# Windowed attention in a decoder block: scores folded into 128 columns, probabilities parted by GpSimd, output turns one unit later

**Profiler page.** One profiled execution on the slowest core, in us unless ns is written; L12 is line 12 of the kernel. 1 busy time (PEld: TensorE's weight loads), 2 busy tenths in 40 slices (PEclk: granted clock), 3 DMA queues, 4 the chain that ended last, 5 costly groups with the idle time before them and its releaser, 6 DMA issues.

```text
span 2307.3 us, 34028 instructions; the slowest of 8 cores (2304.6 to 2307.5 us)
## 1 busy us (share of the span) xinstructions
PE 2240.4 (97%) x12118; PEld 1066.3 (46%) x12118; DVE 1029.4 (45%) x1558; ACT 657.7 (29%) x1126; POOL 576.3 (25%) x630
## 2 busy tenths in 40 slices
PE   6999999999999999999999999999999999999996
PEld 3544445444555444444444444444444444444443
DVE  5558887887997111121232422322312312315535
ACT  5447555766777101101112000000000000002433
POOL 0220000111776111111143122021021121124665
PEclk9999999999999999999999999999999999999998
DMA  9653152433121544344484364444433344364503
GB/s 236 166 92 65 29 92 40 74 56 64 32 54 29 101 77 79 66 81 83 92 205 78 65 118 73 75 80 83 74 73 73 74 78 88 73 110 73 92 10 137
DMA packets 33797, 192.60 MB, mean 83 GB/s; under 512 B 3681, under 2 KB 5089, under 8 KB 13665
## 3 DMA queue, kind: packets, MB, share of 16 engines
q0 software_dynamic: 23360, 154.94, 37.9%
q1 hardware_dynamic: 9554, 34.18, 4.4%
q10 hardware_dynamic: 720, 1.31, 0.2%
HBM read 336.96 MB, written 8.39 MB: 150 GB/s over the span
## 4 chain that ended last, share of the span: by engine, by line
PE 89%; DVE 5%; ACT 2%; issue 2%; POOL 0%; DMA 0%; DVEq 0%; SPq 0%; ACTq 0%; POOLq 0%
PE pb L608 53%; PE pb L616 13%; PE pb L1007 13%; PE pb L795 2%; ACT arena L1134 1%; DVE arena L1421 1%; DVE arena L1548 1%; PE pair L713 1%; PE pb L653 1%; DVE arena L1564 1%; PE pb L1030 1%; DVE arena L1456 1%; PE pb L727 0%; PE pair L717 0%; PE pair L672 0%
## 5 line engine op out<-in xcount | busy, mean ns | idle before, releaser
L608 PE MATMUL pb<-arena 128*128 128x512 bf16 x5632 | 1222.8, 379 | 1.1 <-DVE arena L1554 0.7
L608 PEld LDWEIGHTS pb<-arena 128*128 128x128 bf16 x5632 | 550.8, 98 | 667.0 <-issue 4.6
L616 PE MATMUL pb<-arena 128*128 128x512 bf16 (+1 forms) x1760 | 391.6, 376 | 0.0
L1007 PE MATMUL pb<-arena 128*128 128x512 bf16 x1408 | 305.2, 379 | 0.3 <-DVE arena L1745 0.3
L1342 ACT ACTIVATE arena<-pb 128x512 f32<-128x512 f32 x88 | 52.3, 597 | 781.6 <-DVE pb L1724 781.6
L616 PEld LDWEIGHTS pb<-arena 128*128 128x128 bf16 x1760 | 165.4, 98 | 187.0 <-issue 4.4
L1707 DVE TENSOR_TENSOR arena<-pb,arena 128x512 f32<-128x512 f32 x224 | 154.8, 691 | 217.0 <-PE pb L1007 144.7
L1007 PEld LDWEIGHTS pb<-arena 128*128 128x128 bf16 x1408 | 137.7, 98 | 166.9 <-issue 1.3
L1724 DVE TENSOR_TENSOR pb<-pb,arena 128x512 f32<-128x512 f32 x120 | 83.9, 700 | 284.1 <-PE pb L608 270.0
L1456 DVE SCALAR_TENSOR_TENSOR arena<-arena 128x1024 f32<-128x1024 f32 x132 | 172.5, 1307 | 15.6 <-ACT arena L1118 9.8
L1745 DVE TENSOR_TENSOR arena<-pb,arena 128x512 bf16<-128x512 f32 x88 | 60.9, 692 | 244.7 <-PE pb L608 244.7
(11 more groups left out here) (222 smaller groups left out, 1921.3 us busy)
## 6 DMA issues: line engine op xcount, KB each, us to landing
arena<-w_in POOLq DMA_DIRECT2D x52, 1024.0 KB, 9.9
arena<-w_gate POOLq DMA_DIRECT2D x22, 1024.0 KB, 9.1
arena<-w_up POOLq DMA_DIRECT2D x22, 1024.0 KB, 9.1
arena<-w_down POOLq DMA_DIRECT2D x20, 1024.0 KB, 9.1
arena<-xr SPq DMA_DIRECT2D x8, 1024.0 KB, 12.8
arena<-xpr SPq DMA_DIRECT2D x8, 1024.0 KB, 12.7
arena<-w_ssd_br POOLq DMA_DIRECT2D x8, 1024.0 KB, 9.0
arena<-w_o POOLq DMA_DIRECT2D x8, 1024.0 KB, 13.7
```

The source lines that it names most:

```text
L608: ins = e.matmul(out=bk[:, 0:MW], lhsT=wb[:, k, cb * 128:(cb + 1) * 128], rhs=src[:, k, tg * MW:(tg + 1) * MW], start=(k == 0), stop=(k == ...
L616: ins = e.matmul(out=bk[:, 0:b - a], lhsT=wb[:, k, cb * 128:(cb + 1) * 128], rhs=src[:, k, a:b], start=(k == 0), stop=(k == KC - 1))
L1007: ins = e.matmul(out=bk[:, 0:MW], lhsT=wdn[cp][0][:, k, cb * 128:(cb + 1) * 128], rhs=ACTT[:, ring + k, tg * MW:(tg + 1) * MW], start=(k = ...
```

**Old kernel.**

- Time, median of 3 runs: 2310.51 us (2309.2 to 2312.06)
- Profiled execution's own time: 2309.83 us
- Its span on the slowest core: 2307.3 us on the page (cores 2304.6 to 2307.5)
- Granted clock of TensorE, per core: 0.995 to 0.996
- PE, busy: 2240.4 us (97%)
- DVE, busy: 1029.4 us (45%)
- ACT, busy: 657.7 us (29%)
- POOL, busy: 576.3 us (25%)
- Chain that ended last: PE 89%, DVE 5%, ACT 2%, issue 2%

**Task.**

```python
def sliding_window_sink_attention(q, k, v, sinks):      # blocks of 128 queries, 128 keys before and 128 own
    kw, vw = banded(k), banded(v)
    scores = jnp.einsum('bnqhgd,bnkhd->bnhgqk', qb, kw) * (HEAD_DIM ** -0.5)
    qi = jnp.arange(ATTN_BLOCK)[:, None] + ATTN_BLOCK
    kj = jnp.arange(2 * ATTN_BLOCK)[None, :]
    dist = qi - kj
    valid = (dist >= 0)[None] & (dist < WINDOW)[None] & (key_pos >= 0)      # WINDOW = 128
    scores = jnp.where(valid[None, :, None, None], scores, -jnp.inf)
    m = jnp.maximum(scores.max(axis=-1), sink)
    e = jnp.exp(scores - m[..., None])
    probs = e / (e.sum(axis=-1) + jnp.exp(sink - m))[..., None]
    out = jnp.einsum('bnhgqk,bnkhd->bnqhgd', probs, vw)
```

**Modification.** The scores' columns of the block before are written over those of the own block where k > q (a predicated copy in PSUM), so maxima, exponentials and turns work on 128 columns for each head in place of 256. The mask matmul stays for the first query block only. After the turn GpSimd parts the 128 columns into own and before with two selections, and the values wait for that. The rows of the exponents (`rows_of_a`) are copied two units ahead in place of one, and the outputs are turned at t+7 in place of t+6.

```diff
-        attE = [A.lo_alloc([128, 4, 256], BF16) for _ in range(2)]
+        attE = [A.lo_alloc([128, 4, 128], BF16) for _ in range(2)]
+        att_spare = [A.lo_alloc([128, 512], BF16) for _ in range(2)]
...
-        AT_TICK = {t + 6: n // 4 for t, n in SC_TICK.items() if n % 4 == 3}
+        AT_TICK = {t + 7: n // 4 for t, n in SC_TICK.items() if n % 4 == 3}
... TensorE: scores, probs_turned, values
-                    for hh in range(2):
-                        e.matmul(out=bk[:, hh * 512:(hh + 1) * 512], lhsT=identb, rhs=bc(maskb[0 if j else 1].unsqueeze(1), [128, 2, 256]), start=True, stop=False)
+                    if j == 0:
+                        for hh in range(2):
+                            e.matmul(out=bk[:, hh * 512:(hh + 1) * 512], lhsT=identb, rhs=bc(maskb[1].unsqueeze(1), [128, 2, 256]), start=True, stop=False)
...
-                                           rhs=KT[hs, b, j * 128:j * 128 + 256], start=False, stop=(i == 1))
+                                           rhs=KT[hs, b, j * 128:j * 128 + 256], start=(j > 0), stop=(j > 0 or i == 1))
...
-                    for kb in range(2):
-                        for i in range(4):
-                            ins = e.transpose(out=bk[:, (kb * 4 + i) * 128:(kb * 4 + i + 1) * 128], in_=attE[n % 2][:, i, kb * 128:(kb + 1) * 128], identity=identb)
+                    for i in range(4):
+                        ins = e.transpose(out=bk[:, i * 128:(i + 1) * 128], in_=attE[n % 2][:, i, :], identity=identb)
...
-                    e.wait_ge(s_paux_act, paux.freed(("pt", n)))
+                    e.wait_ge(s_pm, 2 * n + 2)
... ScalarE: exps, probs_copy
-                        ins = e.activation(out=attE[n % 2][:, i, :], in_=pair[:, i * 256:(i + 1) * 256], func=AF.Exp, scale=0.125, bias=a_[:, 1, i:i + 1])
+                        ins = e.activation(out=attE[n % 2][:, i, :], in_=pair[:, i * 256 + 128:(i + 1) * 256], func=AF.Exp, scale=0.125, bias=a_[:, 1, i:i + 1])
...
-                    e.activation(out=attP[n % 2], in_=paux.bank(key).bitcast(BF16).rearrange("p (i q) -> p i q", i=8), func=AF.Copy).then_inc(s_paux_act, 1)
+                    e.activation(out=attP[n % 2][:, 0:4, :], in_=paux.bank(key).bitcast(BF16)[:, 0:512].rearrange("p (i q) -> p i q", i=4), func=AF.Copy).then_inc(s_paux_act, 1)
... VectorE: maxima
-                    chain(e.tensor_reduce(out=a_[:, 0, :], in_=pair.rearrange("p (h k) -> p h k", h=4), axis=AX.X, op=ALU.max))
+                    before, own = (pair.rearrange("p (h z k) -> p h z k", h=4, z=2)[:, :, z, :] for z in range(2))
+                    chain(e.copy_predicated(out=own, mask=bc(maskb[0][:, 128:256].bitcast(U16).unsqueeze(1), [128, 4, 128]), data=before))
+                    chain(e.tensor_reduce(out=a_[:, 0, :], in_=own, axis=AX.X, op=ALU.max))
... GpSimd: new, called last in the unit of the turn (t+3)
+                def probs_parted(n):
+
+                    both, own = attP[n % 2][:, 0:4, :], attP[n % 2][:, 4:8, :]
+                    e.wait_ge(s_paux_act, paux.freed(("pt", n)))
+                    e.affine_select(out=own, in_=both, pattern=[[0, 4], [1, 128]], compare_op=ALU.is_ge, fill=nothing, base=0, channel_multiplier=-1).then_inc(s_pm, 1)
+                    e.wait_ge(s_pm, 2 * n + 1)
+                    e.affine_select(out=both, in_=both, pattern=[[0, 4], [-1, 128]], compare_op=ALU.is_gt, fill=nothing, base=0, channel_multiplier=1).then_inc(s_pm, 1)
...
+                    if t + 2 in LR_TICK:
+                        rows_of_a(LR_TICK[t + 2])
                     if t >= 12:
                         early_weights(t)
...
-                    if t + 1 in LR_TICK:
-                        rows_of_a(LR_TICK[t + 1])
...
+                    if t in PT_TICK:
+                        probs_parted(PT_TICK[t])
```

More of the change, by code:

```diff
@@ L9 @@
 BF16 = mybir.dt.bfloat16
+U16 = mybir.dt.uint16
 I32 = mybir.dt.int32
@@ L393, in build @@
         s_nm = sem("att_max")
+        s_pm = sem("probs_parted")
         s_ex = sem("att_exp")
@@ L1810, in rope_sum @@
                     e.tensor_tensor(out=dst, in0=r1[:, 0:ncols], in1=r2[:, 0:ncols], op=ALU.add).then_inc(s_rope, 1)
+                nothing = e.to_reg(0.0)
+                def probs_parted(n):
[4 more added lines that the diff above has]
+                    e.affine_select(out=both, in_=both, pattern=[[0, 4], [-1, 128]], compare_op=ALU.is_gt, fill=nothing, base=0, channel_multiplier=1).then_inc(s_pm, 1)
                 def row_heads(p, c):
```

**Forecast.** The prediction took TensorE to set the pace around the change. A 21 us gain less 13 us for the output turn's waits (14 us against some 1 us before) made it 8 us faster: 2303 us, range 2292 to 2317.

**After the run.** The edit cost 1.0% of the run time.

| | before | changed |
|---|---|---|
| Time, median | 2311.28 us (2309.2 to 2312.83) | 2337.77 us (2331.01 to 2677.08) |
| Ratio to before, 95% interval | | 1.0101 (1.0065 to 1.0136) |
| Span of a typical core | 2306.8 us | 2316.9 us |
| Profiled execution, its own time | 2309.83 us | 2344.25 us |
| DVE / POOL busy | 1029.4 / 576.3 us | 1038.9 / 641.6 us |

A forecast was written before the change was run, and what follows sets the result against it.

The forecast's parts named there:

- The price of VectorE's steps: VectorE, each unit: maxima fall from 1222 to about 610 ns, a 691 ns predicated copy comes ahead; 0.35 us added, 11 us over 32.
- The adverse case named in the prediction: Predicated copy on PSUM takes about twice 0.69 us, VectorE sets the last part's period, kernel ends near 2318 us; slower: 0.22.
- The gain of the fold: Whole kernel: 7.5 us from the last part, 10 us from units ahead, 4 us of idle time: 21 us.
- the work removed: TensorE, 100 to 820 us: 56 of 64 mask matmuls and half of 256 turns go, 17 us and 10 us at most.
- TensorE "keeps most of its saving": In the 17 units ahead of the last part, TensorE keeps most of the time saved: 10 us.
- TensorE sets the pace: Around the change, TensorE was taken as the engine that bounds the kernel; no separate size given.
- The idle time before the masks: TensorE's 13.2 us waiting for ScalarE's exponentials: about 5 us back as exponentials and copy are halved; 4 us in the sum.
- The dense last part: 15 units at the end, VectorE idle only 0.86 us a period: each shortens about 0.5 us, not 1.2 us; 7.5 us.
- GpSimd off the path: GpSimd's two selections cost about 1.04 us each; values come two units after the turns, so they delay nothing.
- The wait of the output turn: Output turn waits for the probabilities' copy: about 4 us in three of eight blocks, 2 us in a fourth, 14 us.

**Why the prediction was wrong: a wait that was seen but sized without the clock, and a gain that VectorE took back.**

(A typical core below is the median span over the cores whose mean granted clock was 0.986 or more. A unit is one projection of 16 matmuls, a piece the attention of 4 heads for one query block.)

Main cause: turning the outputs one unit later. The turned probabilities, the values and the turned outputs take two banks of PSUM in turn, each claim waiting until the claim two before it has been read out. In its new place the outputs' turn needs the bank that the probabilities' turn of the same unit has just filled, so TensorE stands idle until ScalarE has copied them: 18.7 us in four places, and its granted clock falls to 0.50 behind the longest. With the turn put back one unit the changed kernel's typical core fell from 2316.9 to 2301.1 us; with the late turn alone, and nothing folded, the kernel before went from 2306.8 to 2331.1 us for a typical core, ratio 1.0098, beside 1.0101 for the whole change. With the turn put back the ratio was 0.9996 (0.996 to 1.0033).

The prediction said 2303 us, 8 us faster, with a range of 2292 to 2317 us; the ratio says about 23 us slower. Point by point:

- **The price of VectorE's steps: right, and a little under the forecast in sum.** The predicated copy over 128x512 of PSUM was put at 691 ns from the nearest row; it took 690 ns. The maxima over 128 columns took 692 ns, where about 610 ns was expected. From the start of the first of these steps to the step behind the maxima it was 1.60 us in place of 1.34 us, so the fold adds 0.26 us a piece, where 0.35 us was forecast. The adverse case named in the prediction, a copy of twice that price, did not occur.
- **The gain of the fold: wrong, 21 us forecast (its terms, 7.5, 10 and 4 us, add up to 21.5 us) and 5.7 us measured**, by a typical core with the outputs' turn put back (2306.8 to 2301.1 us). On TensorE the work removed was near the forecast: masks 17.0 us less, as forecast, turns 7.2 us less and not 10 us. Three steps of the sum failed.
  - *TensorE "keeps most of its saving", 10 us, in the 17 units ahead of the dense last part.* In the first seven pieces it did keep some (52.3 to 50.3 us from piece 0 to 6). In the ten behind them it lost 1.7 us, 163.6 us in place of 161.9 us. There VectorE also handles the state pieces and was busy 135 of 160 us already, and TensorE's waits for VectorE's SiLU products grew from 1.6 to 6.0 us. Leaving out the copy alone took those waits to 2.1 us, the ten pieces to 156.6 us and 13.2 us off the typical core, which shows VectorE as the engine that set the pace. TensorE had been 98% busy in that stretch (157.3 of 160 us), and that was read as "TensorE sets the pace"; it hid that a second engine stood close behind.
  - *The idle time before the masks, 13.2 us, was to shrink by about 5 us* (4 us in the sum), since exponentials and copy are cut in half. It grew to 16.3 us with the turn put back. In the two longest of these waits ScalarE itself stood idle for VectorE ahead of the exponentials, 3.0 us in place of 1.5 us in the longer, so halving ScalarE's steps did not help. Without the copy it was 11.9 us.
  - *The dense last part was to give 7.5 us.* From piece 16 to 31 it gave 3.2 us (152.9 to 149.7 us, one core of each). The sum left out the clock here too: behind the two longest waits for exponentials, 3.2 and 4.0 us, 16 matmuls took 5.0 and 5.7 us and not 3.6 us, 3.4 us in sum on that core. In the kernel before the same two waits were 2.2 and 2.6 us, and the matmuls behind them took 3.6 us.
- **GpSimd off the path: right.** Its selections took 869 and 964 ns, where 1.04 us was forecast; TensorE waited 0.6 us for them in all with the turn put back, and in the changed kernel as it is no wait of TensorE was for them on cores 1 and 7. But VectorE's 44 SiLU products took 1286 ns each in place of 1221 ns, 2.9 us in all. Whether the selections do that is open, as no run leaves them out; nor does one put the earlier copying of the exponents' rows back.
- **The wait of the output turn: right in its mechanism and place, too small in its size.** Three waits of 4 us and one of 2 us were forecast, 14 us; they were 4.3, 4.4, 7.9 and 2.1 us, 18.7 us. The long one lies in a unit in which ScalarE also makes the rows of the exponents, ahead of the copy that TensorE waits for; ScalarE itself stood idle 3.0 us there until VectorE's split of them was done.
- **The clock: left out of the sum.** The 14 us were taken as idle time alone. The units behind the three long waits take 4.7 to 6.1 us and not 3.6 us, as the granted clock has fallen, to 0.50 behind the longest, and then rises. Filling the waits with matmuls that nobody reads brought the typical core from 2316.9 to 2310.6 us: 6.3 us. The Trainium skill, "TensorE: Matmul & The Clock Gate", Part 1, says that an idle TensorE drops to 1.2 GHz and gets 2.4 GHz back only by being busy. The trace agrees: 0.50 in the 5 us behind the idle stretch of 7.9 us, and 1.00 throughout where the same stretch was filled.
- **The pairs of cores at 0.81: not foreseen.** The typical core explains 10.1 us. The rest, some 13 us, is that in each of the changed kernel's four compared executions pairs of cores had a mean clock of 0.976 to 0.981, and the spans of such cores came to 2329.1 us at the median (14 of 32 cores). In the profiled one this was a stretch of 160 to 176 us at a granted clock of 0.81; the others have no trace. In the same stretch of the changed kernel, core 2 and then core 1 of the same die:

```profile
core 2: us, PE busy (x) PEld busy (x) DVE busy (x) ACT busy (x) POOL busy (x), PEclk, DMA share, GB/s
...
545.00:610.00 65.00, 62.01 (x351) 29.23 (x349) 50.06 (x76) 34.68 (x60) 27.50 (x27) 0.81 0.21 41
```

```profile
core 1: us, PE busy (x) PEld busy (x) DVE busy (x) ACT busy (x) POOL busy (x), PEclk, DMA share, GB/s
...
545.00:610.00 65.00, 59.82 (x418) 30.59 (x417) 57.30 (x90) 41.80 (x77) 35.20 (x34) 1.00 0.21 42
```

What brings these stretches about stays open. Cores with a mean clock of 0.976 to 0.984 were seen in 4 of 4 compared executions of the changed kernel, 2 of 7 with the turn put back, 3 of 8 with the waits filled, and in 1 of 27 of the kernel before, none of 7 with the late turn alone and none of 3 without the fold's copy. So the kernels with the fold's copy had them more often and the late turn alone did not bring them, but the counts are small, and one stretch of the changed kernel began near 37 us, ahead of all attention work. The Trainium skill, the same page, in its note on a peak-current limiter in Part 1, gives this level (13/16 of 2.4 GHz) as one that takes a whole die while dense matmuls last. Here the level agrees, 0.81, and the extent does not: two cores of a die had it, and the other two stood at 1.00 from 545 to 610 us.

The sum as measured, for a typical core: 5.7 us less by the fold, 9.5 us more by the waits (the 15.8 us of the late turn less the clock's share) and 6.3 us more by the clock behind them, 10.1 us in all; and about 13 us more by the lowered clock of pairs, since the slowest core sets the time.

**What to carry to other kernels.**

Before an operation is moved by one unit, write down the claims of its ring in the new order: where it comes to need the bank that the same unit has just filled, the whole round trip through the engine that empties it becomes idle time of the filler. Where that is TensorE, look at the granted clock behind the wait too: here it cost 6.3 us on top. When work is moved from the busiest engine to the second, read the second's busy share stretch by stretch: at 135 of 160 us there was little room here for even 0.3 us a piece. If a wait of TensorE can't be avoided, lay other work in it: here even matmuls that nobody reads took 6.3 us off a typical core.

**What the runs showed of the hardware.**

Adding 158 matmuls of 128x252 to TensorE's queue made a typical core 6.3 us faster, as its clock stayed at 2.4 GHz through the four waits that they filled. A wait of 4.0 us that was not filled, in the same kernel, still left 0.83 on average from 480 to 490 us. Within one execution, pairs of cores of one die can stand at a granted clock of 0.81 for about 160 us (455 to 615 us on cores 2 and 3, 37 to 213 us on cores 4 and 5) while the other pair of the die was at 1.00 from 545 to 610 us and at 0.99 to 1.00 from 40 to 210 us, at some 12 us for the core that has it.
